# A gated delta-rule layer on eight cores: one weight tile loaded in halves, and two steps of VectorE moved within each group

## The chip, the cores and the metric

The kernel runs on all 8 cores of one Trainium2 chip. Each core computes 64 of the 512 tokens, and no core waits for another. The time is device microseconds of the slowest core. Three runs of the kernel before gave 477.59, 478.46 and 483.18 us, median 478.46.

## What is computed

One layer: a gated DeltaNet mixer, then a SwiGLU feed-forward part, each behind an RMSNorm, and a last norm. The reference, cut to what matters:

```python
proj = h @ w_in                                   # q, k, v, z, b, a
qkv = silu(causal_depthwise_conv(qkv, conv_w))    # 4 taps
q, k = l2norm(q), l2norm(k);  beta = sigmoid(b);  g = -exp(a_log) * softplus(a + dt_bias)
# per head, S_t = exp(g_t) S_{t-1} (I - beta_t k_t k_t^T) + beta_t v_t k_t^T ; o_t = S_t q_t
L = where(strict, einsum(k_beta, k) * decay, 0)
sol = triangular_solve(L + eye, [v_beta, k_beta * exp(gc)])
v_new = u_i - w_i S;  o = (q_i exp(g_i)) S + (q k^T * decay) v_new
S = S exp(g_last) + k_dec^T v_new
x = x + (rmsnorm(o) * norm_w * silu(z)) @ w_out
x = x + (silu(h2 @ w_gate) * (h2 @ w_up)) @ w_down;  return rmsnorm(x)
```

## The kernel before, in words

The 16 value heads are worked off as 8 groups (0 to 7) of one key head and two value heads (index `a`). A core sees all tokens up to its own as 4 tiles of 128. Every group has the same course, an instruction stream that is written out by hand for each engine and tied together by semaphores:

- **TensorE** (`delta_rule` from line 1075 on) goes through 8 halves, `half0` to `half7`, that refine a triangular inverse for the two heads in turn. Between them stand "fill" steps: the projections of keys and values that the next groups need, 24 steps of 3 matmuls in groups 1 to 5 (`project_kv`, line 854). After the halves come transposes of the inverse, `turn_keys` (L926) and `key_products` (L918) for group g + 2, a residual (L1129) and a refinement (L1147). The recurrence of the group before is woven in as "hops" (L1006 to L1055).
- **GpSimd** (line 804 and on) splits each half tile of key and value weights into a high part and a low part (`whi`, `wlo`), six such units for a group, which TensorE's fill steps need. Between them it solves the 16 x 16 diagonal blocks of the next group (`solve`, L716 to L737) and adds the mask to the decay table of g + 2 (`mask_rows`, L541). Each is written at a fixed place among the splits, so a late block solve holds up the splits behind it.
- **VectorE** multiplies the key products with the decay (`times_decay`, L1709, into `amat`), keeps one part of it (`keep_own_decay`, L1715), spreads the solved blocks over `pmat` (`spread_solved`, L1732), which `half0` and `half1` of the next group need, makes the result of the inverse (`yfin`, L1877), which the next group's `half0` waits for as well, convolves keys and values tap by tap (L1676), and makes the decayed keys (`decayed_keys`, L1724), which the first hop over the state in the next group needs.
- **ScalarE** applies the activations and copies PSUM to SBUF. `silu_k` (L1351) needs the last tap of the keys, and `turn_keys` on TensorE waits for it.
- **SyncE** issues every transfer on one queue in program order. The product with the decay of group g + 2 goes to DRAM (`store_a`, L572), comes back as packed diagonal blocks (`load_blocks`, L579), GpSimd solves them in group g + 1, and the result goes out and comes back once more (`store_solved` L585, `load_packed` L590) for `spread_solved(g + 2)`. In between stand the weight loads.

Ahead of group 0 the projections of q and of z are made from "wide" tiles of 2 MB in four slots `big[0]` to `big[3]`. The z projection has four tiles: tile 0 comes in two halves into `big[2]`, tile 1 whole into `big[3]`, tiles 2 and 3 whole into `big[0]` and `big[1]` once the q projections have freed these. TensorE takes tiles 0 and 1 ahead of group 0, and tiles 2 and 3 as fill steps within group 0. Each load raises the slot's semaphore by 16, and the users wait for a count.

The profile's line numbers are those of the kernel before; in the changed one, lines behind 623 stand 2 or more lower.

## Time and profile before

The profiled execution took 477.02 us as a run, and the span from its first to its last instruction on the slowest core, core 0, is 475.2 us; the other cores' spans are 464.5 to 474.6 us (core 6: 473.4, core 7: 465.3).

| of the span, core 0 | busy us | share |
|---|---|---|
| TensorE, matmuls | 420.8 | 89% |
| VectorE | 278.5 | 59% |
| ScalarE | 239.1 | 50% |
| GpSimd | 228.7 | 48% |

The granted clock of TensorE is a mean 0.978 of full speed on core 0. TensorE is the engine that is hardly ever idle, so what counts is each wait of it and what ended that wait. The rows further down tell who released it. A row of a timeline gives the start in us, the time that the instructions took together, the engine, line, operation, output and inputs, their count, and in brackets how long the engine was idle before and which instruction or transfer ended that. The groups can be told by the first L1097 of TensorE in each, which needs `pmat` of L1732.

### The profile page before, as it was taken

What the parts mean: (1) busy time and instruction counts of PE and PEld (TensorE: products, weight loads), DVE (VectorE), ACT (ScalarE), POOL (GpSimd) and SP (SyncE); (2) the same over time, 40 slices, a digit from 0 to 9 for tenths busy, and PEclk for the clock granted to TensorE, in tenths of its full rate; (3) what the DMA queues carried; (4) which work ended last, traced back from release to release, by engine and by line L of the source; (5) the groups of instructions that cost most, each with busy time, mean ns of one, the idle gap of its engine ahead of it and who ended that gap; (6) DMA issues with size and microseconds to landing.
All of it is one profiled execution on the core that took longest, in us unless ns stands there. A gap on an engine that the chain in (4) does not pass through costs nothing.

```text
span 475.2 us, 6950 instructions; the slowest of 8 cores (464.5 to 475.2 us)
## 1 busy us (share of the span) xinstructions
PE 420.8 (89%) x2439; PEld 300.8 (63%) x2439; DVE 278.5 (59%) x563; ACT 239.1 (50%) x604; POOL 228.7 (48%) x306
## 2 busy tenths in 40 slices
PE   1899979499989899899899979989798999999996
PEld 0565646468877787678688768877675675233432
DVE  1874748655867686687687768668836563100000
ACT  2625652139637855774683784676258451021111
POOL 0662084596389459849956966985900000000000
PEclk9999997969999999999999999999999999999999
DMA  7994396952541345165052034112039759999990
GB/s 172 362 312 149 102 299 174 278 226 57 139 171 57 78 135 221 18 179 222 6 169 65 1 90 109 42 55 52 0 88 363 290 178 309 372 316 336 334 364 28
DMA packets 36227, 82.17 MB, mean 173 GB/s; under 512 B 18080, under 2 KB 27232, under 8 KB 32608
## 3 DMA queue, kind: packets, MB, share of 16 engines
q1 hardware_dynamic: 36192, 81.72, 53.6%
q8 instruction: 20, 0.33, 0.3%
q14 instruction: 15, 0.12, 0.1%
HBM read 76.70 MB, written 5.01 MB: 172 GB/s over the span
## 4 chain that ended last, share of the span: by engine, by line
PE 55%; DVE 20%; DMA 10%; ACT 7%; issue 5%; POOL 3%; SPq 1%; DVEq 0%; ACTq 0%; POOLq 0%
PE bank L854 15%; PE bank L1243 8%; PE bank L1264 4%; PE bank L1104 4%; PE bank L1097 3%; DVE kdec L1724 3%; DMA big<-in_wide_tiles 3%; DVE amat L1709 3%; PE bank L1027 3%; DVE amat L548 3%; PE bank L1129 3%; PE bank L1006 3%; PE bank L904 2%; DMA xt<-in_x_tiles 2%; DVE kf L1676 2%
## 5 line engine op out<-in xcount | busy, mean ns | idle before, releaser
L1473 ACT CAST yr<-bank 128x256 fp32r<-128x256 f32 (+1 forms) x128 | 54.7, 480 | 87.9 <-PE bank L1104 87.9
L854 PE MATMUL bank<-h_hi,wlo 128*128 128x512 f32 x192 | 84.8, 442 | 13.2 <-DVE wlo L1590 9.4
L854 PE MATMUL bank<-h_hi,whi 128*128 128x512 f32 x192 | 77.0, 401 | 0.0
L854 PE MATMUL bank<-h_lo,whi 128*128 128x512 f32 x192 | 76.5, 398 | 0.0
L804 POOL CAST whi<-wraw 128x512 fp32r<-128x512 f32 x47 | 38.9, 828 | 66.1 <-PE bank L854 37.3
L806 POOL TENSOR_TENSOR wlo<-wraw,whi 128x512 fp32r<-128x512 f32 x47 | 62.8, 1336 | 3.8
L854 PEld LDWEIGHTS bank<-h_hi,wlo 128*128 128x128 f32 x192 | 37.1, 193 | 21.1 <-issue 11.9
L1104 PE MATMUL bank<-yr,pmat 128*128 128x256 f32 (+1 forms) x256 | 42.5, 289 | 0.7 <-DVE pmat L1847 0.7
L854 PEld LDWEIGHTS bank<-h_hi,whi 128*128 128x128 f32 x192 | 36.9, 192 | 8.6
L1676 DVE SCALAR_TENSOR_TENSOR va<-raw,cols,va 128x512 f32<-128x512 f32 x48 | 38.5, 856 | 6.0 <-ACT va L1386 6.0
L854 PEld LDWEIGHTS bank<-h_lo,whi 128*128 128x128 f32 x192 | 37.4, 195 | 4.3 <-issue 0.2
L1097 PEld LDWEIGHTS bank<-pmat,yr 128*128 128x128 f32 x192 | 28.2, 196 | 17.3 <-DVE pmat L1732 7.5
L1104 PEld LDWEIGHTS bank<-yr,pmat 128*128 128x128 f32 x256 | 34.8, 194 | 3.9 <-DVE pmat L1847 2.9
L1097 PE MATMUL bank<-pmat,yr 128*128 128x128 f32 x192 | 32.3, 292 | 5.6 <-DVE pmat L1732 4.8
L1847 DVE TENSOR_TENSOR pmat<-bank,cst 128x512 fp32r<-128x512 f32 x48 | 32.4, 679 | 6.6 <-PE bank L1104 6.6
L719 POOL TENSOR_TENSOR blk_t<-blk_t 64x64 f32<-64x64 f32 (+3 forms) x56 | 30.9, 552 | 4.4
L1676 DVE SCALAR_TENSOR_TENSOR kf<-raw,cols,kf 128x512 f32<-128x512 f32 x24 | 27.0, 1125 | 9.5 <-ACT kf L1395 9.3
L716 POOL TENSOR_TENSOR blk_t<-blk_a,blk_x 64x64 f32<-64x64 f32 (+3 forms) x40 | 31.5, 796 | 2.0
L1776 DVE SCALAR_TENSOR_TENSOR rbuf<-bank,gates,vn 128x128 f32<-128x128 f32 x48 | 14.6, 346 | 30.2 <-PE bank L1006 17.8
L889 PE MATMUL bank<-big,h_own 128*64 128x256 f32 x128 | 19.7, 472 | 9.9 <-DMA big<-in_wide_tiles 9.9
L1939 DVE TENSOR_TENSOR acts<-bank,sg 128x256 f32<-128x256 f32 (+1 forms) x6 | 2.4, 402 | 44.5 <-ACT sg L1561 44.5
L1243 PE MATMUL bank<-big,h 128*64 128x512 f32 x64 | 28.3, 595 | 0.0
(224 smaller groups left out, 838.0 us busy)
## 6 DMA issues: line engine op xcount, KB each, us to landing
wraw<-in_kv_tiles SPq DMA_DIRECT2D x23, 512.0 KB, 6.2
big<-in_wide_tiles SPq DMA_DIRECT2D x5, 2048.0 KB, 17.3
late<-in_ffn_tiles SPq DMA_DIRECT2D x5, 2048.0 KB, 14.6
big<-in_out_tiles SPq DMA_DIRECT2D x4, 2048.0 KB, 8.6
big<-in_ffn_tiles SPq DMA_DIRECT2D x4, 2048.0 KB, 11.6
dcmat<-decay_rows SPq DMA_DIRECT2D x8, 512.0 KB, 5.7
unsolved<-amat SPq DMA_DIRECT2D x8, 512.0 KB, 3.5
last<-in_ffn_tiles SPq DMA_DIRECT2D x2, 2048.0 KB, 14.0
```

What stands on the lines that cost most here:

```text
L716: nc.gpsimd.tensor_tensor(tmp, wide(first, shape), wide(second, shape), ALU.mult).then_inc(solve_step, 1)
L719: nc.gpsimd.tensor_tensor(out, first, second, ALU.add).then_inc(solve_step, 1)
L804: nc.gpsimd.tensor_copy(whi[slot][:, :, :], wraw[n % RAW_RING][:, ks, :]).then_inc(hi_ready, 1)
L806: nc.gpsimd.tensor_tensor(wlo[n % RAW_RING][:, ks, :], wraw[n % RAW_RING][:, ks, :], whi[slot][:, :, :].bitcast(F32), ALU.subtract).then_i ...
L854: mm = nc.tensor.matmul(bank[stream_bank(st)][:, :], w, r[:, k, :], start=(k == 0 and j == 0), stop=(k == KD - 1 and j == 2))
L889: mm = nc.tensor.matmul(bank[stream_bank(st)][a * OWN:(a + 1) * OWN, 0:2 * P], h_own[:, k, P - OWN:P], heads[:, :, a, :], start=(k == 0), ...
L1097: mm = nc.tensor.matmul(b4[a][:, t, :], yr[:, a, t, 1, :], pmat[:, a, t, :], start=True, stop=True)
L1104: mm = nc.tensor.matmul(dst, pmat[:, a, t, :], src, start=True, stop=True)
L1243: mm = nc.tensor.matmul(bank[c % 3][j * OWN:(j + 1) * OWN, 0:width], h2[:, k % HALF, k // HALF, :], slot[:, k, cols], start=(n == 0), stop ...
L1473: op = nc.scalar.copy(yr[:, a, 2 * hf:2 * hf + 2, 0:parts, :], pair[:, :, 0:parts, :])
L1676: nc.vector.scalar_tensor_tensor(out=acc, in0=src, scalar=cw[:, g, 1 + tile, j:j + 1], in1=acc, op0=ALU.mult, op1=ALU.add).then_inc(done i ...
L1847: nc.vector.tensor_tensor(pmat[:, a, :, :], b4[a][:, :, :], over_tiles(LEVEL0 + i - 1), ALU.mult).then_inc(pm_done, 1)
```

## The change

On SyncE's queue, z's tiles 1 and 3 (the second and the last) are loaded in halves. The first half of tile 1 is issued ahead of `store_a(0)`, the second behind `load_blocks(0)`; the first half of tile 3 and one tile of key weights go ahead of `store_solved(0)`, the second half of tile 3 behind `load_blocks(1)`. The counts that users of `big[1]` and `big[3]` wait for are raised to match.

On VectorE, in each group, the keys' last tap stands ahead of the decayed keys; `spread_solved(g + 1)` stands right behind the column factors; and `times_decay(g + 2)` with `keep_own_decay` is the last thing that the group does.

```diff
--- before.py
+++ after.py
@@ -517,10 +517,10 @@
 
 
         ffn_slots = [(late[0], late_in[0], 16), (late[1], late_in[1], 16), (late[2], late_in[2], 16),
-                     (big[2], big_in[2], 64), (big[3], big_in[3], 48), (last[0], last_in[0], 16), (last[1], last_in[1], 16),
-                     (big[0], big_in[0], 64), (big[1], big_in[1], 64),
+                     (big[2], big_in[2], 64), (big[3], big_in[3], 64), (last[0], last_in[0], 16), (last[1], last_in[1], 16),
+                     (big[0], big_in[0], 64), (big[1], big_in[1], 80),
                      (late[0], late_in[0], 32), (late[1], late_in[1], 32)]
-        down_slots = [(late[2], late_in[2], 32), (big[2], big_in[2], 80), (big[3], big_in[3], 64),
+        down_slots = [(late[2], late_in[2], 32), (big[2], big_in[2], 80), (big[3], big_in[3], 80),
                       (last[0], last_in[0], 32), (last[1], last_in[1], 32), (big[0], big_in[0], 80)]
 
         def flat_cols(slot):
@@ -623,22 +623,24 @@
             sp.wait_ge(rows_out, 16)
             load_rows(0)
             load_half_wide(2, 2, 1)
+            sp.wait_ge(x_squared, KD)
+            sp.wait_ge(h_own_ready, KD)
+            load_half_wide(3, 3, 0)
             store_a(0)
             load_blocks(0)
+            load_half_wide(3, 3, 1)
             load_rows(1)
-            sp.wait_ge(x_squared, KD)
-            sp.wait_ge(h_own_ready, KD)
-            load_wide(3, 3)
             sp.wait_ge(big_used, 1)
             load_wide(0, 4)
+            load_kv_tile(5)
+            sp.wait_ge(big_used, 2)
+            load_half_wide(1, 5, 0)
             store_solved(0)
             load_packed(0)
             store_a(1)
             load_rows(2)
             load_blocks(1)
-            load_kv_tile(5)
-            sp.wait_ge(big_used, 2)
-            load_wide(1, 5)
+            load_half_wide(1, 5, 1)
             load_kv_tile(6)
 
             for g in range(GROUPS - 1):
@@ -883,7 +885,7 @@
                 st, s = STREAM.index(("z", n)), (n + 2) % SLOTS
                 if k == 0:
                     stream_free(st)
-                    pe.wait_ge(big_in[s], (32, 16, 32, 32)[n])
+                    pe.wait_ge(big_in[s], (32, 32, 32, 48)[n])
                 heads = big[s][:, k, :].rearrange("p (g a i) -> p g a i", a=2, i=P)
                 for a in range(2):
                     mm = nc.tensor.matmul(bank[stream_bank(st)][a * OWN:(a + 1) * OWN, 0:2 * P], h_own[:, k, P - OWN:P],
@@ -897,7 +899,7 @@
                 if h == 0:
                     stream_free(STREAM.index(("out", 0)))
                 if h % HALF == 0:
-                    pe.wait_ge(big_in[s], 32 if s == 3 else 48)
+                    pe.wait_ge(big_in[s], 64 if s == 1 else 48)
                 if h % 2 == 0:
                     pe.wait_ge(ost_done, h // 2 + 1)
                 for hf in range(2):
@@ -1832,12 +1834,12 @@
                     if g == 0 and n in Q_HALVES:
                         for j in (3, 2) if n == Q_HALVES[0] else (1, 0):
                             convolve_q(j, 1)
-                    if n == HALVES - 1:
-                        decayed_keys(g)
                     if n == UNIT_HALF and g + 1 < GROUPS:
                         unit_plus_n(dve, nc.vector, g + 1)
                     if n in K_TAPS and g + 2 < GROUPS:
                         convolve_k(g + 2, CONV - 2 - K_TAPS.index(n))
+                    if n == HALVES - 1:
+                        decayed_keys(g)
 
                 for n in range(HALVES):
                     i, a = n // 2, n % 2
@@ -1867,9 +1869,8 @@
                 evac_with("window2")
                 if g + 2 < GROUPS:
                     column_factors(g + 2)
-                    times_decay(g + 2)
-                    for a in range(2):
-                        keep_own_decay(g + 2, a)
+                if not is_last:
+                    spread_solved(g + 1)
                 if g > 0:
                     hop(g - 1, "o", NT - 1)
                 for a in range(2):
@@ -1884,8 +1885,6 @@
                         nc.vector.tensor_tensor(vn[:, 1, ts, :], b4[1][:, ts, :],
                                                 nk[:, g, ts].unsqueeze(2).to_broadcast([P, ts.stop - ts.start, P]),
                                                 ALU.mult).then_inc(last_vn_done[1], 1)
-                if not is_last:
-                    spread_solved(g + 1)
                 evac_with("window4")
 
                 dve.wait_ge(qs_done, 1)
@@ -1897,6 +1896,10 @@
                     dve.wait_ge(qsum_done, 1)
                     nc.vector.tensor_scalar(qterm[:, :], bank[QSUM_BANK][:, 0:GROUPS], EPS * P, EPS * EPS * P, ALU.mult,
                                             ALU.add).then_inc(qterm_done, 1)
+                if g + 2 < GROUPS:
+                    times_decay(g + 2)
+                    for a in range(2):
+                        keep_own_decay(g + 2, a)
 
             for g in range(GROUPS):
                 delta_rule(g)
```

The queue of SyncE in the first part of the program (`big_79` is slot 3 with z's tile 1, `big_77` slot 1 with tile 3, `big_76` slot 0 with tile 2, `wraw_86` a tile of key and value weights), as a difference from the order before:

```order
 L566 DMA dcmat<-decay_rows 128x1024
 L598 DMA big_78<-in_wide_tiles 128x2048
+L598 DMA big_79<-in_wide_tiles 128x2048
 L572 DMA unsolved<-amat_97 128x8x128
 L579 DMA blk_a<-unsolved 64x16x16
+L598 DMA big_79<-in_wide_tiles 128x2048
 L566 DMA dcmat<-decay_rows 128x1024
-L593 DMA big_79<-in_wide_tiles 128x4096
 L593 DMA big_76<-in_wide_tiles 128x4096
+L560 DMA wraw_86<-in_kv_tiles 128x1024
+L598 DMA big_77<-in_wide_tiles 128x2048
 L585 DMA solved<-blk_x 64x256
```

Half of tile 1 now stands ahead of `store_a(0)` (`unsolved`), and half of tile 3 ahead of `store_solved(0)` (`solved`); the other half of tile 3 follows later, behind `load_blocks(1)`.

VectorE late in group 1, where the halves end, before:

```order
L1847 TENSOR_TENSOR pmat<-bank,cst 128x512
L1630 TENSOR_TENSOR raw<-bank,rs_row 128x512
L1724 TENSOR_TENSOR kdec<-ktok_95,cd 128x512 x2
L1676 SCALAR_TENSOR_TENSOR kf_110<-raw,cols,kf_110 128x512
L1865 SCALAR_TENSOR_TENSOR fmat<-bank,cst 128x512 x2
```

and now:

```order
L1849 TENSOR_TENSOR pmat<-bank,cst 128x512
L1632 TENSOR_TENSOR raw<-bank,rs_row 128x512
L1678 SCALAR_TENSOR_TENSOR kf_110<-raw,cols,kf_110 128x512
L1726 TENSOR_TENSOR kdec<-ktok_95,cd 128x512 x2
L1867 SCALAR_TENSOR_TENSOR fmat<-bank,cst 128x512 x2
```

The last tap (`kf`) and the decayed keys (`kdec`) have changed places. Further on in the same group, from the last column factor to the end of the group, before:

```order
L1700 TENSOR_TENSOR cd<-cc,gates 128x8
L1709 SCALAR_TENSOR_TENSOR amat_98<-bank,cc,dcmat 128x128 x8
L1715 TENSOR_TENSOR dg_112<-cst,dcmat 128x64 x2
L1807 SCALAR_TENSOR_TENSOR of<-bank,rstd,sz 128x128
L1877 TENSOR_TENSOR yfin<-bank,yr 128x512 x2
L1732 TENSOR_TENSOR pmat<-packed,cst 128x512 x2
L1630 TENSOR_TENSOR raw<-bank,rs_row 128x512
L1893 TENSOR_TENSOR qhat_116<-qhat_116,qs 128x128
```

and now:

```order
L1702 TENSOR_TENSOR cd<-cc,gates 128x8
L1734 TENSOR_TENSOR pmat<-packed,cst 128x512 x2
L1809 SCALAR_TENSOR_TENSOR of<-bank,rstd,sz 128x128
L1878 TENSOR_TENSOR yfin<-bank,yr 128x512 x2
L1632 TENSOR_TENSOR raw<-bank,rs_row 128x512
L1892 TENSOR_TENSOR qhat_116<-qhat_116,qs 128x128
L1711 SCALAR_TENSOR_TENSOR amat_98<-bank,cc,dcmat 128x128 x8
L1717 TENSOR_TENSOR dg_112<-cst,dcmat 128x64 x2
```

The eight products (`amat`) and the two `dg` moved from ahead of `yfin`, `pmat`, `raw` and `qhat` to behind them all, and `pmat<-packed` moved ahead of `of` and `yfin`.

## Rows read from the trace of the kernel before

**Rows 1.** The waits of the whole span: engine, line, releaser, us, times, longest.
```profile
PE bank L926 <- ACT kf L1351: 8.7, 6, 1.8
```

**Rows 2.** Timeline of TensorE, first part: start, us, instructions, idle before and releaser.
```profile
70.84 9.74 PE L889 MATMUL bank<-big,h_own 128*64 128x256 f32 x64 [3.29 <-DMA big<-in_wide_tiles]
95.70 1.97 PE L889 MATMUL bank<-big,h_own 128*64 128x256 f32 x8 [6.66 <-DMA big<-in_wide_tiles]
...
126.32 0.63 PE L1097 MATMUL bank<-pmat,yr 128*128 128x128 f32 x4 [0.36 <-DVE qterm L1898]
```

**Rows 3.** Timeline of VectorE, first part.
```profile
78.59 1.29 DVE L1732 TENSOR_TENSOR pmat<-packed,cst 128x512 fp32r<-128x512 f32 x2 [0.28 <-DMA packed<-solved]
...
99.78 0.69 DVE L1847 TENSOR_TENSOR pmat<-bank,cst 128x512 fp32r<-128x512 f32 x1 [6.57 <-PE bank L1104]
```

**Rows 4.** Timeline of SyncE's queue, first part: start, us of issuing, transfer.
```profile
73.16 0.47 SPq L585 DMA_DIRECT2D solved<-blk_x  x1
...
81.60 0.43 SPq L593 DMA_DIRECT2D big<-in_wide_tiles  x1
```

**Rows 5.** Timeline of TensorE, where groups 2, 4, 5, 6 start, and within 4.
```profile
166.64 0.66 PE L1097 MATMUL bank<-pmat,yr 128*128 128x128 f32 x4 [0.74 <-DVE pmat L1732]
...
245.77 0.66 PE L1097 MATMUL bank<-pmat,yr 128*128 128x128 f32 x4 [0.76 <-DVE pmat L1732]
...
270.76 0.47 PE L854 MATMUL bank<-h_hi,wlo 128*128 128x512 f32 x1 [0.31 <-POOL wlo L806]
...
285.20 0.66 PE L1097 MATMUL bank<-pmat,yr 128*128 128x128 f32 x4 [0.76 <-DVE pmat L1732]
...
324.22 0.66 PE L1097 MATMUL bank<-pmat,yr 128*128 128x128 f32 x4 [0.76 <-DVE pmat L1732]
```

**Rows 6.** Timeline of VectorE, end of group 3, and late in group 4.
```profile
241.24 2.16 DVE L1709 SCALAR_TENSOR_TENSOR amat<-bank,cc,dcmat 128x128 f32<-128x128 f32 x8
...
246.24 0.68 DVE L1630 TENSOR_TENSOR raw<-bank,rs_row 128x512 f32<-128x512 f32 x1
246.84 0.28 DVE L1893 TENSOR_TENSOR qhat<-qhat,qs 128x128 f32<-128x128 f32 x1
...
269.87 3.36 DVE L1724 TENSOR_TENSOR kdec<-ktok,cd 128x512 f32<-128x512 f32 x2
```

**Rows 7.** Timeline of GpSimd, group 4.
```profile
252.07 0.85 POOL L734 TENSOR_SCALAR blk_a<-blk_a 64x256 f32<-64x256 f32 x1 [3.80 <-DMA blk_a<-unsolved]
...
269.34 1.28 POOL L806 TENSOR_TENSOR wlo<-wraw,whi 128x512 fp32r<-128x512 f32 x1
```

**Rows 8.** Timeline of SyncE's queue, group 4.
```profile
275.01 0.46 SPq L585 DMA_DIRECT2D solved<-blk_x  x1
```

**Rows 9.** DMA issues of the span: transfer, count, size, us to landing.
```profile
solved<-blk_x SPq DMA_DIRECT2D x8, 64.0 KB, 1.9
packed<-solved SPq DMA_DIRECT2D x8, 64.0 KB, 2.6
```

**Rows 10.** Timeline of VectorE: the unit matrix added in groups 4 and 6.
```profile
257.03 1.42 DVE L548 TENSOR_TENSOR amat<-amat,cst 128x512 f32<-128x512 f32 x2
...
335.49 4.34 DVE L548 TENSOR_TENSOR amat<-amat,cst 128x512 f32<-128x512 f32 x2
```

**Rows 11.** Timeline of TensorE, group 6.
```profile
341.00 0.70 PE L1006 MATMUL bank<-state,kf 128*128 128x256 f32 x2 [3.02 <-DVE state L1789]
```

**Rows 12.** Stretch, us, busy of PE, PEld, DVE, ACT, POOL, granted clock, DMA, GB/s.
```profile
343.00:346.00 3.00, 3.00 (x12) 2.52 (x11) 0.54 (x1) 0.59 (x2) 1.34 (x3) 0.53 0.10 20
```

**Rows 13.** Timeline of TensorE on core 7.
```profile
85.50 1.08 PE L889 MATMUL bank<-big,h_own 128*64 128x256 f32 x8 [2.43 <-DMA big<-in_wide_tiles]
```

**Rows 14.** Stretch on core 7, columns as in rows 12.
```profile
86.50:88.00 1.50, 1.50 (x10) 1.49 (x8) 0.95 (x5) 0.00 (x0) 1.26 (x6) 0.60 0.96 320
```

**Rows 15.** Timeline of SyncE's queue on core 6.
```profile
204.98 0.38 SPq L572 DMA_DIRECT2D unsolved<-amat  x1
```

**Rows 16.** Timeline of GpSimd on core 6.
```profile
216.29 0.93 POOL L734 TENSOR_SCALAR blk_a<-blk_a 64x256 f32<-64x256 f32 x1 [6.47 <-DMA blk_a<-unsolved]
```

## The prediction, made before the changed kernel had run

> **What bounds the kernel now.** I read the busy shares first: TensorE 89%, all others under 60%. So I looked at the waits of TensorE, then, in the timelines, at who released each, and at what that engine had waited for. Group n starts at the first L1097 of TensorE in it.
>
> Ahead of group 1 there are two waits for z tiles: 3.29 us for tile 1 and 6.66 us for tile 3 [rows 2]. In groups 1 to 5 TensorE waits six times in all with group 0, up to 1.8 us, for the activated keys [rows 1]; these are late because the last tap stood behind two decayed-key products that took 3.36 us [rows 6]. At each group's start it waits 0.76 us for `pmat` [rows 5]. Groups 2 to 5 last (324.22 - 166.64) / 4 = 39.4 us each [rows 5].
>
> One small wait matters more than its size: 0.31 us at 270.76 for a low part split by GpSimd [rows 5]. It tells that a second chain is just in time. VectorE ends the product with the decay at 241.24 + 2.16 = 243.40 [rows 6]; the blocks go to DRAM and back, and GpSimd takes them up at 252.07, after idling for them; it splits its second unit in that group until 269.34 + 1.28 = 270.62 [rows 7]. That is 8.7 us of transfers and 18.55 us in GpSimd's own order, and TensorE went on at 270.76.
>
> **The change, part by part.**
>
> *Keys' last tap first.* Nothing is added. The activated keys can come 3.4 us earlier in a group, so the wait of 1.8 us goes. The decayed keys come a tap later and are not needed before a hop of the next group.
>
> *`pmat` early, product with the decay last.* `pmat` no longer stands behind the product, so the wait of 0.76 us can go too. The price is in the other chain. Before, the product was done at 243.40, 2.4 us ahead of group 4's start at 245.77 [rows 5, 6]. Now `yfin`, which TensorE's first half needs, comes first, and then evacuation (0.68), `qhat` (0.28) and the products (2.16) [rows 6]: done about 3.0 us after the group's start, some 5.4 us later against it. Queued behind it are SyncE's store of `amat`, the decay rows, a weight tile and the block load; behind these GpSimd's block solve, and behind that, in GpSimd's order, the splits that TensorE's fill steps wait for.
>
> So the new length of a group is a loop: 3.0 us to the end of the product, 8.7 us of transfers, 18.55 us to the split unit, and TensorE's rest of the group. That rest is 285.20 - 270.76 = 14.44 us [rows 5], less the 1.82 us and 0.76 us waits which the change removes, 11.86 us. Sum 42.1 us, against 39.4 now: **2.7 us more** in each of groups 2 to 5, 10.8 us. A second way round agrees: the solved blocks leave at 275.01, 22.94 us after 252.07 [rows 7, 8], two transfers take 1.9 and 2.6 us [rows 9], and from `pmat` over `yfin` to the start are 2.75 us (two each, with `of` between): 3.0 + 8.7 + 22.94 + 4.5 + 2.75 = 41.9. In group 1 the start itself waits for VectorE's `qterm` [rows 2], which stays ahead of the product; its product ends 2 us behind the start, and the loop gives 41.1 at most against 166.64 - 126.32 = 40.3 now [rows 2, 5]. I take nothing for it, up to 0.8 us as a loss.
>
> *Group 6.* The unit matrix added to `amat` took 4.34 us there, against 1.42 us in group 4 [rows 10], and TensorE waited 3.02 us for what follows it [rows 11] and then ran at a granted clock of 0.53 for the next 3 us [rows 12], which costs another 1.4 us. GpSimd's long products, which stood beside it, move 5 us back. I take 4.0 us as gained, bounds 2.5 and 4.5.
>
> The Trainium skill ("SBUF — State Buffer", section "Who interferes with whom") says that a VectorE instruction with two SBUF inputs and a GpSimd instruction that reads SBUF exclude each other, and that one with a single SBUF input doesn't contend. By that rule the gain in group 6 stands, and the product with the decay, whose other input is PSUM, may stand beside GpSimd's splits for nothing; but GpSimd's long products would then fall on the keys' taps in groups 2 to 5 and hold these up by about 2 us each. The sum would stay, as TensorE waits longer for GpSimd anyway; only a version without that wait would pay, some 8 us.
>
> *The z tiles.* Tile 1's half rides ahead of `store_a(0)`, and the wait of 3.29 us at 70.84 goes. But it is not all kept: TensorE needed `pmat` at 70.84 + 9.74 = 80.6 [rows 2], and VectorE could give it only from 78.59 + 0.65 on, after waiting 0.28 us for the solved blocks [rows 3]. At most 1.3 us remains, and TensorE now stands still for some 3 us before that point; if its clock drops as in group 6, it loses up to 2 us. I take 1 us as lost, bounds 1.3 gained and 2.7 lost. Tile 3 came at 95.70, 14.1 us after its issue at 81.60 [rows 2, 4]. Half of it is now issued 20 us earlier, the rest at about 81, and 1 MB by that rate takes 7 to 9.3 us: there by about 90. VectorE, which ended its work at 99.78 - 6.57 = 93.2 and then waited [rows 3], is the next limit: at most 6.5 us are gained, of which I take 5.5. Together the first part gains **4.5 us**, bounds 2.5 and 7.5.
>
> *Clock.* In the new loop TensorE waits about 5 us in a group, in two places (the unit before the late one is late as well). On core 7 a wait of 2.43 us [rows 13] was followed by a clock of 0.60 [rows 14]. A drop at the first wait only shortens the second; a drop at the second adds about 1.4 us. Over four groups that is 0 to 6 us; I take 1.5.
>
> **Sum.** The profiled execution took 477.0 us (span 475.2 and 1.8 around it). 477.0 - 4.5 + 10.8 - 4.0 + 1.5 = 480.8. The median of the runs shown is 478.5, 1.4 us above that execution, so I forecast **482 us**, which is slightly slower and within 2%. (About 2%, 468.9 to 488.0, is what a measurement of this kernel can tell from no change.)
>
> **The rivals.**
>
> *A, the hidden chain has room.* If the blocks' way through DRAM and GpSimd shrinks when its neighbours move, TensorE's work alone sets groups 1 to 5: 39.4 - 1.82 - 0.76 - 0.31 = 36.5 us, 2.9 less in each, 14.5 in all. 478.5 - 4.5 - 14.5 - 4.0 = 455.5 us. For it: TensorE is 89% busy and these waits are real. Against it: the wait at 270.76, and GpSimd without a gap in that stretch.
>
> *B, the front gives nothing.* Tile 3's half and a key tile are queued ahead of the solved blocks (issued at 73.16 [rows 4]), whose landing VectorE already waits for [rows 3]. Half a megabyte more stands before them; at 2 MB in 14.1 us that is 3.5 us, and the decay rows behind tile 1's half may be late as well. Then 4.5 us of gain are lost: 486.5 us. The Trainium skill ("DMA: Bandwidth & Descriptors", section "Queues, rings and completion order") says that each engine of the DMA consumes a ring's descriptors in order; by that rule alone everything queued ahead delays the solved blocks, and B is the outcome whenever the backlog isn't drained by 73.
>
> *C, slower by over 2%.* The loop hangs on the transfers of the slowest core. On core 6 `amat`'s store was issued at 204.98 [rows 15] and GpSimd took up the blocks at 216.29 [rows 16], 11.3 us and not 8.7. With 2.6 us more in each of four groups and the clock's drop in each (4 us more than taken), 482 + 10.4 + 4 = 496.5 us. It decides from about 10.2 us of transfer in all four groups on, where 488 is passed. Against it: only two groups of core 6 show it, and that core's span is 1.8 us below core 0's.
>
> **How the numbers follow.** The forecast has 0.63, A 0.12, B 0.12, C 0.13. Its own range, with group costs of 2.0 to 3.4 us (8 to 13.6), front 2.5 to 7.5, group 6 2.5 to 4.5 and clock 0 to 6, is about 474.5 to 492. The range of 8 in 10 is 471 to 492: it leaves out A and half of C. Faster by over 2% is A, 0.13; slower is C and the upper end of the forecast and of B, 0.19; within 2% is 0.68.
>
> **What would show it.** The two z waits are gone or under 2 us. TensorE's wait for the keys (L926 before) is gone in groups 1 to 5. In its place stand waits for GpSimd's low part, about 5 us in each of groups 2 to 5, with GpSimd idle longer until the blocks come, at about 11.7 us after a group's start in place of 6.3. Groups 2 to 5 last 42 us, and `pmat` is followed by no wait of TensorE other than on `yfin`. In group 6 the unit matrix takes about 1.5 us. The prediction is wrong if GpSimd takes the blocks up less than 9 us after the group's start, or if TensorE doesn't wait for it.

## The result, and the profile after

The changed kernel took 503.8 us (median of four runs, 500.27 to 504.79), the kernel before 478.6 us beside it: 1.049 times as long, 95% interval 1.038 to 1.059. Forecast were 482 us and a range of 471 to 492. It is slower than the range allows. Run again on another chip, it gave 1.060 (1.051 to 1.070). All ratios in this document leave out executions in which the cores of a die ran slower at a lower clock, as happens with any of these kernels, so some rest on two to four executions.

The slowest core is now core 2, span 502.9 us; core 0, whose rows stand ahead of the prediction, has 492.7 us. The page of core 2, its busy shares, its chain of waits and two groups of instructions:

```profile
PE 432.7 (86%) x2439; PEld 314.2 (62%) x2439; DVE 279.9 (56%) x563; ACT 240.1 (48%) x604; POOL 211.0 (42%) x306
...
PE 39%; POOL 19%; DMA 16%; DVE 12%; issue 5%; ACT 1%; POOLq 0%; DVEq 0%; ACTq 0%
...
L856 PE MATMUL bank<-h_hi,wlo 128*128 128x512 f32 x192 | 89.1, 464 | 37.8 <-POOL wlo L808 27.9
...
L736 POOL TENSOR_SCALAR blk_a<-blk_a 64x256 f32<-64x256 f32 x8 | 6.7, 843 | 89.8 <-DMA blk_a<-unsolved 89.8
```

TensorE is down from 89% to 86%. TensorE waits 27.9 us for low parts split by GpSimd, and GpSimd stands idle 89.8 us until the blocks come. GpSimd and the transfers were 3% and 10% of the chain of waits before and are 19% and 16% now. So the second chain of the prediction decides, as forecast; what is off is how long it is, and what happens outside groups 2 to 5. The same group as in [rows 5 to 8], group 4, on core 2, in the timelines of TensorE, SyncE's queue and GpSimd:

```profile
257.97 0.63 PE L1099 MATMUL bank<-pmat,yr 128*128 128x128 f32 x4 [0.33 <-DVE yfin L1878]
...
279.70 0.79 PE L856 MATMUL bank<-h_hi,wlo 128*128 128x512 f32 x1 [3.58 <-POOL wlo L808]
...
289.00 0.47 PE L856 MATMUL bank<-h_hi,wlo 128*128 128x512 f32 x1 [1.90 <-POOL wlo L808]
...
302.60 0.63 PE L1099 MATMUL bank<-pmat,yr 128*128 128x128 f32 x4 [0.33 <-DVE yfin L1878]
```

```profile
260.56 0.38 SPq L572 DMA_DIRECT2D unsolved<-amat  x1
...
265.08 0.62 SPq L579 DMA_DIRECT2D blk_a<-unsolved  x1
```

```profile
271.92 0.84 POOL L736 TENSOR_SCALAR blk_a<-blk_a 64x256 f32<-64x256 f32 x1 [12.27 <-DMA blk_a<-unsolved]
...
287.25 1.60 POOL L808 TENSOR_TENSOR wlo<-wraw,whi 128x512 fp32r<-128x512 f32 x1
```

Read it as the loop of the prediction. From the group's start to the product's store 2.59 us (forecast 3.0); from the store to GpSimd's first use of the blocks 11.36 us (8.7); from there to the end of the second split 16.93 us (18.55); 0.15 us later TensorE goes on, and from there to the next start are 13.60 us (11.86). Sum 44.63 us, forecast 42.1. On core 0, group 3, the same reading gives 2.58 + 9.10 + 17.51 + 0.14 + 14.91 = 44.24 us. The means of groups 2 to 5:

| term | forecast | core 0 now | core 2 now |
|---|---|---|---|
| start to the product's store | 3.0 | 2.59 | 2.79 |
| store to the first use of the blocks | 8.7 | 9.13 | 11.56 |
| to the end of the second split | 18.55 | 17.14 | 16.93 |
| to the next start | 11.86 | 14.34 | 13.56 |
| sum | 42.1 | 43.2 | 44.8 |

The last term is long because of the clock. The timeline of TensorE on core 0 and the windows (busy time of PE, PEld, DVE, ACT, POOL, then granted clock, share of the DMA engines, GB/s):

```profile
230.62 0.50 PE L856 MATMUL bank<-h_hi,wlo 128*128 128x512 f32 x1 [1.84 <-POOL wlo L808]
...
236.78 0.66 PE L1106 MATMUL bank<-yr,pmat 128*128 128x128 f32 x4 [1.34 <-DVE pmat L1849]
...
239.93 0.77 PE L856 MATMUL bank<-h_hi,wlo 128*128 128x512 f32 x1 [1.90 <-POOL wlo L808]
```

```profile
228.00:230.00 2.00, 0.79 (x7) 0.59 (x6) 1.69 (x4) 0.00 (x0) 1.92 (x3) 1.00 0.52 213
236.00:238.00 2.00, 1.22 (x12) 0.94 (x12) 2.00 (x4) 1.98 (x3) 1.84 (x4) 1.00 0.00 0
238.00:240.00 2.00, 0.10 (x3) 0.10 (x1) 2.00 (x2) 1.51 (x4) 1.92 (x3) 0.82 0.00 0
240.00:242.00 2.00, 2.00 (x5) 1.63 (x6) 2.00 (x2) 0.00 (x0) 1.92 (x2) 0.50 0.00 0
242.00:244.00 2.00, 2.00 (x9) 1.71 (x9) 0.26 (x1) 0.28 (x1) 1.84 (x4) 0.50 0.00 0
244.00:246.00 2.00, 2.00 (x11) 2.00 (x10) 0.00 (x0) 1.71 (x3) 1.92 (x3) 0.50 0.15 33
246.00:248.00 2.00, 2.00 (x17) 1.88 (x15) 0.00 (x0) 1.92 (x8) 1.44 (x2) 0.97 0.74 66
```

Three waits, of 1.84, 1.34 and 1.90 us, end at 230.62, 236.78 and 239.93 us. By the means of the rows the granted clock falls within the third, at about 239.3 us, to 0.50, the lower of its two levels, and stays there until about 246.1, 6.8 us. Before it was 1.00 in the whole of groups 1 to 5. The same work, the eight transposes of L1117, takes 1.91 us instead of 1.03. The mean granted clock of groups 1 to 5 of this core is 0.96, 0.92, 0.92, 0.96 and 0.92: in groups 1 and 4 the stretch at half speed is only about 3.3 us long, behind waits of about 1.0, 1.3 and 1.9 us; in group 5, behind the same waits, it is the longer one.

The middle one of the three waits comes from a tap of the keys (`kf`) on VectorE. It took 0.92 us in the kernel before; now it stands beside one of GpSimd's long products and takes 2.29, and the `pmat` that TensorE waits for is behind it:

```profile
233.83 2.29 DVE L1678 SCALAR_TENSOR_TENSOR kf<-raw,cols,kf 128x512 f32<-128x512 f32 x1
236.05 0.68 DVE L1849 TENSOR_TENSOR pmat<-bank,cst 128x512 fp32r<-128x512 f32 x1
```

Added up for the slowest core against core 0 before and against the prediction (which foresaw a span of about 479); core 2 itself started group 1 at 118.7 us before:

| stretch | core 0 before | forecast | core 2 now | off by |
|---|---|---|---|---|
| start of group 1 | 126.3 | 121.8 | 123.75 | +1.9 |
| group 1 | 40.3 | 40.3 | 44.97 | +4.7 |
| groups 2 to 5 with the clock | 157.6 | 169.9 | 179.3 | +9.4 |
| group 6 | 36.9 | 32.9 | 41.2 | +8.3 |
| group 7 to the end | 114.1 | 114.1 | 113.6 | -0.5 |

### The profile page after: what moved, and what is told of

It reads as the page before. It is cut to its first block, busy times and chain, and to the rows that moved or that the text cites. A ratio compares the mean times of both kernels' runs of the same rounds, so it can differ in the third digit from the quotient of the medians.

```text
span 502.9 us, 6952 instructions; the slowest of 8 cores (482.6 to 502.9 us)
## 1 busy us (share of the span) xinstructions
PE 432.7 (86%) x2439; PEld 314.2 (62%) x2439; DVE 279.9 (56%) x563; ACT 240.1 (48%) x604; POOL 211.0 (42%) x306
## 4 chain that ended last, share of the span: by engine, by line
PE 39%; POOL 19%; DMA 16%; DVE 12%; issue 5%; ACT 1%; POOLq 0%; DVEq 0%; ACTq 0%
PE bank L856 8%; PE bank L1245 8%; DMA blk_a<-unsolved 7%; POOL blk_t L718 6%; DMA unsolved<-amat 5%; PE bank L1266 4%; POOL blk_t L721 3%; PE bank L906 3%; POOL wlo L808 3%; DVE amat L1711 3%; DMA packed<-solved 3%; POOL dcmat L541 3%; DVE qacc L1749 2%; PE bank L1131 2%; PE bank L868 2%
## 5 line engine op out<-in xcount | busy, mean ns | idle before, releaser
L856 PE MATMUL bank<-h_hi,wlo 128*128 128x512 f32 x192 | 89.1, 464 | 37.8 <-POOL wlo L808 27.9
L856 PE MATMUL bank<-h_hi,whi 128*128 128x512 f32 x192 | 80.8, 421 | 0.0
L856 PE MATMUL bank<-h_lo,whi 128*128 128x512 f32 x192 | 80.7, 420 | 0.0
L856 PEld LDWEIGHTS bank<-h_hi,wlo 128*128 128x128 f32 x192 | 39.3, 205 | 46.3 <-POOL wlo L808 21.0
L806 POOL CAST whi<-wraw 128x512 fp32r<-128x512 f32 x47 | 31.3, 666 | 57.5 <-PE bank L856 35.0
L1106 PE MATMUL bank<-yr,pmat 128*128 128x256 f32 (+1 forms) x256 | 44.7, 300 | 3.9 <-DVE pmat L1849 3.9
L856 PEld LDWEIGHTS bank<-h_hi,whi 128*128 128x128 f32 x192 | 39.4, 205 | 9.6
L736 POOL TENSOR_SCALAR blk_a<-blk_a 64x256 f32<-64x256 f32 x8 | 6.7, 843 | 89.8 <-DMA blk_a<-unsolved 89.8
L856 PEld LDWEIGHTS bank<-h_lo,whi 128*128 128x128 f32 x192 | 40.0, 208 | 4.6 <-issue 0.2
L1678 DVE SCALAR_TENSOR_TENSOR va<-raw,cols,va 128x512 f32<-128x512 f32 x48 | 33.2, 745 | 3.2 <-ACT va L1388 3.2
L1678 DVE SCALAR_TENSOR_TENSOR kf<-raw,cols,kf 128x512 f32<-128x512 f32 x24 | 23.3, 972 | 9.5 <-ACT kf L1397 9.3
## 6 DMA issues: line engine op xcount, KB each, us to landing
big<-in_ffn_tiles SPq DMA_DIRECT2D x4, 2048.0 KB, 11.3
```

Source lines behind the costliest of these rows:

```text
L806: nc.gpsimd.tensor_copy(whi[slot][:, :, :], wraw[n % RAW_RING][:, ks, :]).then_inc(hi_ready, 1)
L856: mm = nc.tensor.matmul(bank[stream_bank(st)][:, :], w, r[:, k, :], start=(k == 0 and j == 0), stop=(k == KD - 1 and j == 2))
L1106: mm = nc.tensor.matmul(dst, pmat[:, a, t, :], src, start=True, stop=True)
L1678: nc.vector.scalar_tensor_tensor(out=acc, in0=src, scalar=cw[:, g, 1 + tile, j:j + 1], in1=acc, op0=ALU.mult, op1=ALU.add).then_inc(done i ...
```

## The experiments

**Taking the change apart.** Theory T: the late product with the decay carries the loss. Theory R: the other edits do, SyncE's queue above all. Of four kernels each has a part of the change.

*Only the product last*, as in the diff of the change, but with `spread_solved` in its old place:

```
                 column_factors(g + 2)
-                times_decay(g + 2)        # and keep_own_decay
...
                 qterm
+                times_decay(g + 2)        # and keep_own_decay
```

> The kernel before with one edit: the product with the decay moved to the end of the group on VectorE; the unit matrix's spread into pmat, the keys' last tap and SyncE's queue stay as before. Theory T (the late product alone carries the loss: blocks taken up later, TensorE waits for GpSimd's low parts, and its granted clock falls to 0.5 for about 6.5 us in each group, 3.2 us lost each time): groups 1 to 5 last 42 to 45 us as in the changed kernel, time 494 to 504 us, ratio to before 1.03 to 1.05. Theory R (the other three edits, SyncE's queue above all, carry it): groups 1 to 5 at 40 to 41 us, time 480 to 485 us, ratio below 1.015.

Measured 499.3 us, ratio 1.040 (1.028 to 1.053); groups 2 to 5 last 43.5 us on core 0.

*All but that*, the changed kernel with the product back in its old place:

```
                 column_factors(g + 2)
+                times_decay(g + 2)
                 spread_solved(g + 1)
```

> The changed kernel with the product with the decay back behind the column factors; z halves, keys' last tap first and early pmat stay. Theory T: GpSimd takes the blocks up about 6 us after the group's start again and the low parts are in time; groups 1 to 5 last 37.5 to 39 us, since the keys' wait of up to 1.8 us is gone; time 468 to 476 us, ratio 0.98 to 0.995. Theory R: 495 us or more, ratio over 1.03.

Measured ratio 1.002 (0.997 to 1.007). T holds: undoing this one edit undoes the loss. But T's own forecast of a gain failed. The next two runs take the keys' tap and z's halves by themselves, and neither gains.

*Only the keys' last tap first:*

```
-                    if n == HALVES - 1: decayed_keys(g)
                     if n in K_TAPS ...: convolve_k(...)
+                    if n == HALVES - 1: decayed_keys(g)
```

> The kernel before with one edit: the keys' last tap ahead of the decayed keys. Theory T: TensorE's wait for the activated keys (8.7 us in six places on core 0) goes; the period of the other chain is then 27.25 us from the product's end to the split unit and 12.1 - 1.8 us from there to the next product, 37.5 us; time about 471 us, ratio 0.985. Rival: the low part of GpSimd is late by just as much, the wait only changes its name, time 478 us, ratio 1.00.

Measured 0.998 (0.993 to 1.004): the rival was right. The waits of core 0 in this kernel (engine, line, releaser, us, times, longest):

```profile
PE bank L854 <- POOL wlo L806: 9.5, 5, 1.9
```

The 8.7 us of [rows 1] are gone, and 9.5 us for GpSimd's low part have come: as the 0.31 us of [rows 5] said, that chain had no room. On this core the blocks came 10.0 to 11.8 us after the store in groups 1 to 5; its groups 2 to 5 last 41.0 us. On core 4, at 7.8 to 9.8 us, they last 39.2.

*Only z's halves:*

> The kernel before with one edit: SyncE's queue of the first part as in the changed kernel (z's second and last tile in halves). Theory T: group 1 starts at 120 to 125.5 us as in the changed kernel (before: 116 to 126 on the eight cores), so no gain: 476 to 482 us, ratio 0.995 to 1.01. Theory R: 490 us or more. The prediction's own term: 4.5 us gained, 474 us.

Measured 1.002 (0.996 to 1.007). Group 1 starts at 120.9 to 127.1 us, mean of the cores 124.0, against 122.3 before. The waits only have other names; in the changed kernel, core 0:

```profile
66.70 0.66 PE L880 MATMUL bank<-cst,qtok 128*128 128x128 f32 x4 [2.61 <-ACT sz L1339]
...
79.78 1.11 PE L1099 MATMUL bank<-pmat,yr 128*128 128x128 f32 x4 [4.67 <-DVE pmat L1734]
...
101.23 1.11 PE L1099 MATMUL bank<-pmat,yr 128*128 128x128 f32 x4 [3.92 <-DVE pmat L1849]
```

**The transfers.** The blocks' load stands behind the decay rows and a tile of weights. Moved up:

```
 store_a(g + 2)
+load_blocks(g + 2)
 load_rows(g + 3)
 load_kv_tile(n)
...
-load_blocks(g + 2)
```

> The changed kernel with SyncE's block load moved up: issued right behind the store of amat, ahead of the decay rows (0.5 MB) and the key or value tile (0.5 MB) that stood between. Theory T (the loop runs through the transfers, and these take 8.8 to 12.5 us from the store to GpSimd's first use because of what is queued between): store to first use about 5 us, the low parts in time or under 1 us late, granted clock 1.00 in most of groups 1 to 5, groups 37.5 to 40 us; time 476 to 486 us, ratio 0.995 to 1.015. Rival L (the two transfers have a fixed latency of 3.5 and 5.2 us whatever stands beside them): store to first use 8 us or more, groups 42 to 44 us, time 498 us or more, ratio over 1.035.

Measured 1.036 (1.025 to 1.047). (In the first part `load_blocks(1)` moved up in the same way.) From the store to the first use it is 6.2 to 9.2 us in groups 1 to 5 over the cores, instead of 7.9 to 12.5; groups 2 to 5 last 41.7 us on core 0. So the number is L's and the cause is in between: the store alone still takes 3.2 to 3.8 us until the dependent load is issued, with nothing behind it in the queue, and only the load got faster. T as I wrote it asked too much of this edit.

The same in the kernel before, alone and with the keys' tap:

> The kernel before with the block load right behind the store of amat and nothing else. Theory T: GpSimd is no longer just in time, but TensorE waits for the keys' last tap (1.8 us) and pmat (0.76 us) all the same; only the 0.3 us waits for the low part go: 476 to 479 us, ratio 0.995 to 1.00. Rival: decay rows and tiles that come later hold up GpSimd's splits or masks: ratio over 1.01.

> The kernel before with the keys' last tap ahead of the decayed keys and the block load right behind the store. With the tap alone the wait for the keys only turned into one for GpSimd's low part (9.5 us in five places on core 0). Theory T: with the transfers 3 us shorter both waits go, the clock stays at 1.00, groups 1 to 5 last 37 to 38 us, time 466 to 471 us, ratio 0.975 to 0.985. Rival: VectorE or ScalarE is the next limit just behind, ratio 0.99 to 1.00.

Measured 1.010 (1.003 to 1.017) and 0.998 (0.995 to 1.002). Alone it costs 1%, which I can't place. With it the tap's groups are short (38.6 us on core 0, groups 2 to 5) and TensorE waits for no low part in groups 2 to 5 there; the two together are 1.2% better than the queue's edit alone, but no better than before. On the mean of its cores group 1 starts at 126.0 us, against 122.3 in the kernel before on another chip. `load_blocks(1)` was moved in that first part too; that this is the cause isn't shown.

**The clock.** Eight matmuls that nothing reads, ahead of the second wait for a low part:

```
+if k == 0 and m >= 12 and m % 6 == 0:
+    for _ in range(8): matmul(bank of the next tile, h_hi, h_hi)
 pe.wait_ge(lo_ready, m)
```

> The changed kernel with eight more matmuls of 128x512 in each group, ahead of TensorE's second wait for a low part; they write the bank that the next tile's first matmul overwrites, and nothing reads them. They take about 8 x 0.23 = 1.9 us, as long as the wait of 1.9 us. Theory T (the granted clock of 0.5 behind that wait is due to TensorE's standing still and costs 3.2 us in each of five groups): clock 0.95 or more in groups 1 to 5, groups 2 to 3 us shorter, time 485 to 494 us, 0.965 to 0.98 of the changed kernel's 503.8. Rival W (the fall of the clock is no consequence of the waits, or only moves to another wait): clock 0.92 to 0.95 in the groups as before, time 500 us or more.

Measured 1.054 (1.043 to 1.064), no faster than the changed kernel: by its time W. But the windows of core 0 say otherwise:

```profile
204.00:246.00 42.00, 37.90 (x233) 31.63 (x233) 32.70 (x60) 25.78 (x69) 27.31 (x40) 1.00 0.41 118
```

The granted clock is 1.00 in group 3 (this row) as in groups 1, 2 and 4; in group 5 it fell all the same (mean 0.96). Groups 2 to 4 last 41.5 us each. To set that against the changed kernel the transfers must be alike, as they differ from run to run: here GpSimd took up the blocks 7.9 to 8.6 us after the store. Core 0 of the changed kernel, in the run of the next paragraph, had 8.0 to 8.8 us in groups 2 to 5. Its groups 2 and 3:

```profile
163.90:207.10 43.20, 38.28 (x225) 32.56 (x225) 30.79 (x59) 25.33 (x68) 26.85 (x39) 0.92 0.41 121
207.10:249.20 42.10, 37.27 (x225) 31.57 (x226) 30.75 (x59) 25.30 (x68) 27.31 (x39) 0.96 0.40 118
```

So a group lasts 41.5 us at a clock of 1.00, 42.1 at 0.96 and 43.0 to 43.2 at 0.92: the clock costs 0.6 or about 1.6 us. The 3.1 us that half speed costs in the rows are not all gained, since TensorE then waits 0.9 us for `yfin` at the start of each group and the product is done 0.7 us later. On cores 4 to 7 of the profiled execution the blocks came 9.3 to 13.9 us after the store, and core 7 waits 5.26 us for a low part ahead of the first unit, within which its clock falls to 0.50 again; the extra matmuls stand only at the second wait. So the clock's share is read from one core at like transfers, and the time of the whole doesn't show it.

**The early spread.** The changed kernel beside itself with `spread_solved` back behind `yfin`:

> The changed kernel itself, run again beside the next three so that they can be held against it on one chip. Both theories: ratio to before 1.04 to 1.06. In its groups 1 to 5 the cores whose store of amat is taken up by GpSimd after 9 us last about 43 us a group, cores where it takes 11 to 12 us about 45 us.

> The changed kernel with the spread of the solved blocks into pmat back in its old place, behind yfin; the product stays last. Theory T (the late product carries the loss; the early spread only moves a wait): within 1% of the changed kernel, ratio to before 1.035 to 1.055. Rival S (the early spread costs by itself: it takes 2.38 instead of 1.28 us, and of and yfin stand behind its wait for the solved blocks, 5.45 us in group 6): group 6 and each of groups 1 to 5 about 1 us shorter, 6 to 10 us in all, ratio 1.025 to 1.035.

Measured 1.060 (1.051 to 1.070) and 1.042 (1.030 to 1.054). The intervals just overlap, so by the ratios a cost of up to 2% for the early spread is open, and T's 1% isn't shown either. The traces show a part of what Rival S names. On the mean of the eight cores groups 2 to 5 last 42.8 us with the spread in its old place and 43.1 with the early one, and group 6 lasts 35.1 and 37.6 us, though in both kernels the solved blocks of group 7 are late on four cores. The early spread takes 2.38 us instead of 1.28, and in group 6 it waits for the solved blocks in front of all that TensorE needs. VectorE and TensorE on core 2 of the changed kernel:

```profile
298.45 2.37 DVE L1734 TENSOR_TENSOR pmat<-packed,cst 128x512 fp32r<-128x512 f32 x2
...
385.35 1.29 DVE L1734 TENSOR_TENSOR pmat<-packed,cst 128x512 fp32r<-128x512 f32 x2 [5.12 <-DMA packed<-solved]
386.56 0.34 DVE L1809 SCALAR_TENSOR_TENSOR of<-bank,rstd,sz 128x128 f32<-128x128 f32 x1
```

```profile
386.96 0.47 PE L1057 MATMUL bank<-cst,of 128*128 128x128 f32 x1 [5.74 <-DVE of L1809]
```

**GpSimd's part of the loop.** The masks of the decay rows, 2.8 us, stand in GpSimd's order between the blocks and the second split, while GpSimd idles ahead of the blocks. So they go there:

```
 if part == 3:
+    mask_rows(g + 2)
     solve(g + 1, 0 and 1)
 elif part == 4:
-    mask_rows(g + 2)
     solve(g + 1, 2)
```

> The changed kernel with GpSimd's two masks and the copy of qhat (2.8 us) moved ahead of the block solve, into the time in which GpSimd waits for the blocks. Theory T (the loop of product, transfers, GpSimd's order and TensorE's rest sets groups 1 to 5): 1.2 to 2.8 us leave the loop in front of the second split, ScalarE's waits for the masks (3.05 and 1.07 us) go, groups 1 to 5 are 1.5 to 3 us shorter each, ratio to before 1.015 to 1.03. Rival (the transfers or the clock alone set them): no shorter, ratio 1.04 or more.

Measured 1.028 (1.016 to 1.039), beside 1.060 for the changed kernel on the same chip. Groups 2 to 5 last 40.4 us on core 0. The loop is confirmed from its third term: from the first use of the blocks to the end of the second split core 0 takes 14.3 us on the mean of groups 2 to 5, 17.1 in the changed kernel. The groups are shorter by less, 2.2 us on core 0 against the changed kernel on the same chip (42.6) and 1.2 us on the mean of the cores (41.9 against 43.1). The rest of the gain in time lies outside them: core 7, the slowest of the changed kernel's profiled execution there, started group 1 at 129.7 us and starts it at 123.0 here. ScalarE's waits for the masks are gone too; what they had cost isn't shown.

> The kernel before with the keys' last tap ahead of the decayed keys and GpSimd's masks moved ahead of the block solve. With the tap alone TensorE waited for the low part instead (0.998). Theory T: the masks fit into GpSimd's idle 3.8 us, the second split comes up to 2.8 us earlier, and both chains have room: groups 1 to 5 last 37.5 to 38.5 us, ratio 0.98 to 0.99. Rival: decay rows land after the blocks, the masks hold up the solve, or another engine is next: ratio 0.995 or more.

Measured 0.982 (0.970 to 0.993). TensorE waits for neither the keys nor a low part on core 0 now:

```profile
235.70 0.78 POOL L538 COPY qhat<-dcmat 128x128 f32<-128x128 f32 x1 [1.25 <-DMA dcmat<-decay_rows]
236.56 2.87 POOL L541 TENSOR_TENSOR dcmat<-dcmat,cst 128x512 f32<-128x512 f32 x2
239.40 0.84 POOL L734 TENSOR_SCALAR blk_a<-blk_a 64x256 f32<-64x256 f32 x1
...
253.04 1.29 POOL L806 TENSOR_TENSOR wlo<-wraw,whi 128x512 fp32r<-128x512 f32 x1
```

```profile
231.95 0.66 PE L1097 MATMUL bank<-pmat,yr 128*128 128x128 f32 x4 [0.77 <-DVE pmat L1732]
...
269.16 0.66 PE L1097 MATMUL bank<-pmat,yr 128*128 128x128 f32 x4 [0.77 <-DVE pmat L1732]
```

The masks fill the gap ahead of the blocks, which have landed when the masks are done; what GpSimd waits for is now the decay rows. The second split ends 22.4 us after the group's start (24.9 before), and 269.16 - 231.95 = 37.2 us a group.

> The kernel before with GpSimd's masks ahead of the block solve and nothing else. Theory T (two chains set groups 1 to 5 within 0.3 us of each other: GpSimd's low part and the keys' last tap): TensorE still waits up to 1.8 us for the keys, groups 1 to 5 last 38.5 to 39.5 us, ratio 0.99 to 1.00. Rival (the masks alone made the gain of the version with both edits): groups 37.2 to 37.6 us, ratio 0.975 to 0.985.

> The keys' last tap first and GpSimd's masks first, run again with more rounds: 0.975 to 0.99 by theory T, groups 1 to 5 at 37.2 to 37.6 us on cores whose blocks are taken up within 10.5 us of the store. Rival: the first measurement was a lucky one, 0.99 to 1.00.

> The same two edits and z's tiles in halves. Theory T (the front is set by decay rows, solved blocks and VectorE, so z's halves only rename the wait): group 1 starts at 120 to 127 us as without them, ratio within 0.01 of the version without, 0.975 to 0.995. Rival, the prediction's own term: the front gives 4.5 us once the groups don't take it back, ratio below 0.97.

Measured, in this order, 0.992 (0.988 to 0.996), 0.978 (0.972 to 0.985) and 0.990 (0.988 to 0.993). The masks alone give 37.6 us a group on core 4, so they carry most of it there, against my T; TensorE's wait for the keys is at most 0.4 us on that core, where it was 1.8. VectorE's row there goes with it:

```profile
224.56 1.84 DVE L1724 TENSOR_TENSOR kdec<-ktok,cd 128x512 f32<-128x512 f32 x2
```

The decayed keys, ahead of the tap, take 1.84 us instead of 3.36 [rows 6]. The tap adds about 1.4% in the time of the whole with them and nothing without. Z's halves add nothing, and are 1.2% behind the version without them. The front isn't where they lose: group 1 starts at 121 to 129 us, mean 123.1, against 122.9 and 125.1 in the two runs without them. In the profiled execution groups 2 to 5 last 38.9 to 39.4 us on six of the eight cores and 37.3 and 37.6 on the other two; without z's halves it was 38.7 to 39.3 us on two cores only. On core 0, one of the six, GpSimd waits 3.5 to 5.6 us for the decay rows in groups 1 to 5. Whether z's halves bring that about or another execution would have fewer such cores, these runs don't tell. The version with the tap and the masks beats both kernels.

## Why the prediction was wrong, point by point

- **The mechanism**: right for groups 2 to 5. A loop through product, transfers, GpSimd's order and TensorE's rest sets them, and `p_only` and the version without it place the loss in the late product. What failed are the sizes of the terms, the transfers above all, and the steps for group 1, group 6 and the front.
- **Transfers, 8.7 us in the sum**: this is the term that failed for the slowest core. It was one group of core 0. On core 2 it measured 11.6 us on the mean of groups 2 to 5, 11.4 us in all four, of which a shorter GpSimd term gave back 6.5. Cores 2 and 3 had 10.2 to 12.5 us in groups 1 to 5, cores 0 and 4 had 7.9 to 9.7. Rival C had the mechanism, its place and its price (496.5 us), with a chance of 0.13; the 11.3 us of core 6 [rows 15, 16] were not an oddity of one core but what two or more cores show in the profiled executions of several of these kernels. As the slowest core counts, the sum should have been made with that row. What lies above C's price comes from groups 1 and 6.
- **Clock, 1.5 us in all (0 to 6)**: mis-sized. It falls in each of groups 1 to 5, for 3.3 or 6.8 us on core 0. At like transfers that costs 0.6 or about 1.6 us net, so about 6 us in the five groups of core 0. On core 2 (means 0.92, 0.96, 0.89, 0.92 and 0.92) it is estimated from these at some 7 us or more. I had priced one drop of 1.4 us [rows 12] and then taken one for four groups.
- **Group 1, 0 (up to 0.8 lost)**: failed. It lost 1.9 us on core 0 and 4.9 on core 2 (40.07 before). Its product does end about 2 us behind the start, but its transfers took 9.5 and 10.9 us, and the clock fell there too (a mean 0.96 on core 0 and 0.92 on core 2 in this group, 1.00 on core 0 before).
- **TensorE's rest, 11.86 us, and GpSimd's 18.55 us**: the first is nearly right without the clock: with the extra matmuls and a clock of 1.00 it is 12.6 us on core 0, of which 0.9 are the wait for `yfin`. The second came out 1 to 1.6 us shorter: GpSimd's two pairs of products of 64x64 took 0.79 and 0.61 us on core 0 instead of 1.19 and 1.63.
- **Group 6, 4.0 us gained**: failed on half of the cores, though its own step was right. The unit matrix took 1.28 us on core 0 (1.72 on core 2) instead of 4.34 [rows 10], and the 3.02 us wait [rows 11] is gone. I had placed no user behind the solved blocks of group 7. They leave 24.4 us after the group's start on core 0 and on core 6 alike. But their load back took 7.8 us on core 0 and 2.3 on core 6. On core 0 VectorE waits 5.45 us for it, with `of` and `yfin` queued behind, and TensorE 6.07 us; on core 6 TensorE waits 0.53 us. SyncE's queue, VectorE and TensorE on core 0, then on core 6:

```profile
366.72 0.38 SPq L590 DMA_DIRECT2D packed<-solved  x1
374.57 1.29 DVE L1734 TENSOR_TENSOR pmat<-packed,cst 128x512 fp32r<-128x512 f32 x2 [5.45 <-DMA packed<-solved]
376.18 0.47 PE L1057 MATMUL bank<-cst,of 128*128 128x128 f32 x1 [6.07 <-DVE of L1809]
```

```profile
362.83 0.38 SPq L590 DMA_DIRECT2D packed<-solved  x1
365.18 1.28 DVE L1734 TENSOR_TENSOR pmat<-packed,cst 128x512 fp32r<-128x512 f32 x2
366.78 0.33 PE L1057 MATMUL bank<-cst,of 128*128 128x128 f32 x1 [0.53 <-DVE of L1809]
```

  Group 6 lasts 38.1 to 41.2 us on cores 0, 2, 5 and 7 and 32.0 to 35.0 on the others, 32.0 on core 6, where 32.9 were forecast. On all of these cores three tiles of 2 MB are queued 0.4 us behind that load; on core 0 before they came 5.4 us behind it, and nothing waited for the blocks. That these tiles slow the load on half of the cores is likely and not shown.
- **The front, 4.5 us**: failed. Core 0 gained 0.9 us, the mean of the cores lost 1.4. Rival B had the outcome and one of its two reasons. The decay rows came 1.3 us later for VectorE (64.01 against 62.76), after a wait of 8.25 us where it was 5.80. Its other reason, late solved blocks, didn't decide on core 0: they were stored and loaded back 0.6 to 0.9 us earlier than before and had landed at 78.9 us, just before VectorE's own order, the taps of q, ended at 79.1. Two waits, of 4.67 and 3.92 us, took the place of 3.29 and 6.66 [rows 2], and both are for VectorE's order. Ahead of the second, four instructions on q took 4.56 us beside GpSimd's masks and products; in the kernel before they took 0.74 us.
- **The keys' wait**: gone, as said; the waits for the low part, forecast at 5 us a group, were 2.9 to 3.8 on core 0 and 4.5 to 6.9 on core 2. Two paths were not in the sum at all. TensorE waits 1.3 us in four of groups 1 to 5 on core 0 for the `pmat` behind the grown tap of the keys. And ScalarE waits for GpSimd's masks, 4.1 us in group 3 of core 0; what that costs TensorE isn't shown.
- **The rule of the Trainium skill** ("SBUF — State Buffer", section "Who interferes with whom"), by which a VectorE instruction with two SBUF inputs and a GpSimd instruction that reads SBUF exclude each other: the product with the decay, with one input in PSUM, took 2.15 us beside one of GpSimd's splits (core 0 at 211.01) and as much with no GpSimd instruction beside it (core 2 at 212.51). The tap of the keys grew (2.29 us where 0.92 stood, on core 0), so the rows agree. The prediction had this growth and expected nothing of it in the sum; but it stands ahead of a `pmat` that TensorE waits for. What I left out is that `spread_solved`, whose two inputs are both in SBUF, was moved into the time of a split: 2.38 us for 1.28. The rule would have given that, 1.1 us ahead of a group's start.

## What to carry to other kernels

Before an operation is moved off one chain, add up the other chain that it feeds on the slowest core and in its worst group, transfers included; here 0.3 us of waiting showed that it had no room, and the gain on the first chain only renamed a wait. Follow each late result to its next user as well: the solved blocks of group 7 had none that mattered before. Look first for work in the tight chain that could stand in an idle time of its own engine: moving GpSimd's masks ahead of its wait gained 0.8% alone, and 2% with the keys' tap, where the tap, z's halves and the earlier block load gained nothing alone. And where TensorE is made to wait several times within one group, price the clock behind each such place, in every group.

## What the runs showed of the hardware

The store of `amat` (512 KB) to DRAM and the load of its blocks, up to GpSimd's first use, took 7.9 to 10.1 us in groups 1 to 5 on six cores of the changed kernel and 10.2 to 12.5 on the neighbours 2 and 3. With the tap alone it was 10.0 to 11.9 on cores 0 and 1 and 7.8 to 10.0 on the others. The program on those cores was the same as on the others. With tap and masks the blocks were taken up 9.6 to 10.4 us after the store on cores 0 to 5 and after 10.5 to 13.7 on cores 6 and 7; there, on core 6, GpSimd had waited 3.4 to 5.5 us for the decay rows, not for the blocks. Which cores it meets, and why, stays open; it sets the slowest core as soon as that chain has no room.

The load of 64 KB of solved blocks in group 6 took 7.8 us on core 0 of the changed kernel and 2.3 on core 6, with the same transfers queued behind it.

The granted clock fell to 0.50 within the last of three waits of 1.84, 1.34 and 1.90 us, none of them as long as 2 us. With the last of them filled with matmuls whose results nobody reads, it stayed at 1.00 in groups 1 to 4 of core 0 and fell in group 5.

On VectorE, instructions with two inputs in SBUF took longer beside GpSimd: a tap of 128x512 2.29 us beside a product of 64x512 where it took 0.92 in the kernel before, the pair of `spread_solved` 2.38 beside a split and 1.28 with none. The eight products with one input in PSUM took 2.15 us with and without.
